# Low query parts against all 128 rows of the stacked keys in a stick-breaking attention

## The chip, the cores and the metric

The kernel runs on the 8 cores of one Trainium2 chip. Each core does one block of 128 tokens (its queries) over a window of 1024 tokens that ends with this block; tokens before the start of the sequence are zero and masked. The metric is the device time of the slowest core in microseconds, the median over several runs. The engines of a core are TensorE (PE, with its weight loads shown apart as PEld), VectorE (DVE), ScalarE (ACT), GpSimd (POOL) and SyncE (SP), which issues most DMAs.

## The reference, cut to what matters

A decoder layer: one input projection of the normed tokens feeds three groups of heads (an mLSTM with 4 heads of 128, stick-breaking attention with 4 heads of 64, cross-attention into 256 memory tokens with 4 heads of 64); each group is normed, gated, and all go through one output projection. The change touches the scores `z` of the stick-breaking group:

```
def stick_breaking_attention(q, k, v):
    ...
        z = jnp.einsum("bthd,bshd->bhts", qb, kb) * scale
        strict = jnp.arange(t1)[None, :] < (t0 + jnp.arange(Q_BLOCK))[:, None]
        sp = jax.nn.softplus(z)
        log_beta = z - sp
        log_1m = jnp.where(strict, -sp, 0.0)
        suffix = lax.cumsum(log_1m, axis=3, reverse=True) - log_1m
        a = jnp.where(strict, jnp.exp(log_beta + suffix), 0.0)
        outs.append(jnp.einsum("bhts,bshd->bthd", a, vb))
```

## The kernel before, in words

All work of a core is written out by hand, engine by engine; each engine runs its instructions in the written order and waits on semaphores. Products of full precision are made from parts of a narrower type, `F32R`: a value is split into a high part and a low part (value minus high), and high x high, low x high and high x low are added up in a PSUM bank.

TensorE's order sets the rest. After the keys, memory and values (`keys_of`, `features`, `tokens`, all through `product` at line 503), it interleaves, from about 76 us on, pieces of the mLSTM key projection (`key_part`, 8 matmuls of 512 columns each), the own queries (`own_queries`, lines 668 and 672) and the value projection (`token_part`) with the steps of the four stick-breaking heads:

- `sb_scores(h)`, lines 636, 637 and 639: the scores of head h for 128 queries and 1024 keys, in PSUM banks 4 and 5, 512 keys each;
- `sb_turn(h, part)`, line 649: eight transposes of the weights; `sb_values(h)`, line 657: their product with the values.

ACT reads the scores in `sb_keep(h)` (a sigmoid over 1024 columns, which awaits `z_done`) and in `sb_beta(h)` (which awaits the turns of the head before). DVE runs the cumulative product, `sb_scan(h)` (line 1386), and `sb_share(h)` (line 1392), the product of the two; `sb_turn(h, 0)` waits for that. ACT copies the turned weights (`sb_turned`). In between, DVE has conv taps (line 1371) and splits of weight panels (line 1218) in its written order, and ACT has splits, copies and a table load ahead of the first sigmoid. Memory scores (line 681) and the turn of memory weights (line 693) are small steps around head 0 and 1.

For the scores the keys of head h are stacked in one tile, `k_stack[:, h, :]`, 128 rows: the 64 rows `head_part(k, h)` hold the high parts, the other 64 the low parts, which a DMA moves there (`ks_moved`). The queries are turned with each head twice, one copy over the other, in bank 5 (`q_twice`, line 608); ACT copies them to `q_hi`, DVE writes the low parts `qs_lo` of all 128 rows in one instruction. So one matmul with `q_hi[:, h, :]` as the stationary tile gives high x (high + low). The second, line 637, adds low x high: it takes 64 rows of `qs_lo` and the 64 rows with the high parts of the keys. A bf16 matmul of the identity with a mask (line 639) ends the second bank.

The panels of weights are fetched by SP when `pj_done` (or `z_done`, `av_done`) says that TensorE is done with what was in their room.

Of the kernel before, what the change touches and what calls it, by code (L numbers as in the profile page):

```python
# [100 lines left out]
def hybrid_block(nc, x, x_t, gate_in, mem, mem_t, params, w_in, w_ks, w_vs, w_mem, w_out, g_post, out):  # L101
    with ExitStack() as ctx:
# [13 lines left out]
        def place(reg, name, shape, dt=F32):  # L116
            n = size[dt]
            for d in shape[1:]:
                n *= d
            t = nc.alloc_sbuf_tensor_at(name, shape, dt, offset=reg["at"])  # L120
            reg["at"] += -(-n // 64) * 64
            assert reg["at"] <= reg["end"], name
            return t

        def again(reg, skip=0):
            return {"at": reg["base"] + skip, "end": reg["end"]}
# [123 lines left out]
        qs_lo = place(again(r_sq), "qs_lo", [P, H, P], F32R)  # L250
# [25 lines left out]
        def bank(b, n=HALF, off=0, parts=P):  # L276
            return ps[0:parts, b * HALF + off:b * HALF + off + n]
# [68 lines left out]
        def head_part(t, h):  # L346

            return t[DA * (h % 2):DA * (h % 2) + DA]
# [128 lines left out]
        def _(pe):  # L477
# [147 lines left out]
            def sb_scores(h):  # L625
                if h == 0:
                    pe.wait_ge(p_ready, 1)
                else:
                    pe.wait_ge(k_ready, h)
                    pe.wait_ge(b_ready, h)  # L630
                pe.wait_ge(ks_high, h + 1)
                pe.wait_ge(ks_moved[h], 16)
                k = k_stack[:, h, :]
                for n in range(2):
                    keys = slice(HALF * n, HALF * n + HALF)
                    pe.matmul(bank(4 + n), q_hi[:, h, :], k[:, keys], start=True, stop=False)  # L636
                    pe.matmul(bank(4 + n), head_part(qs_lo, h)[:, h, :], head_part(k, h)[:, keys], start=False,  # L637
                              stop=(n == 0))
                pe.matmul(bank(5, P, HALF - P), identb[:, :], maskb[:, :], start=False, stop=True).then_inc(z_done, 1)

            def sb_turn(h, part):
# [151 lines left out]
            maxima_spread()  # L793
            key_part(0, 1, 0)
            sb_scores(0)
            mem_turn(0)
            key_part(0, 1, 1)
            key_part(0, 1, 2)
            key_part(1, 0, 0)
            sb_scores(1)  # L800
            mem_turn(1)
            key_part(1, 0, 1)
# [4 lines left out]
            own_queries(0)  # L807
            sb_values(0)
            sb_scores(2)
            own_queries(1)  # L810
            sb_turn(1, 0)
# [834 lines left out]
```

## Time and profile before

| | |
|---|---|
| median of 3 runs | 245.14 us (244.67 to 245.21) |
| profiled execution, its own time | 245.16 us |
| its span (first to last instruction, slowest core, core 6) | 243.4 us |
| spans of the 8 cores | 242.1 to 243.4 us |
| PE busy | 234.2 us (96%) |
| PEld busy | 208.1 us (85%) |
| DVE, ACT, POOL busy | 152.6 us, 121.2 us, 22.9 us |

The span is what the trace covers; 1.8 us of the execution's time lie outside it. Busy time is a sum over the whole span and says nothing of which wait ends last; the chain does.

### The profile page before, as it was taken

Reading aid. Unit: us, or ns where it says so; the run is one execution under the profiler, and the core shown is the slowest. Engines: PE = TensorE matmul, PEld = TensorE weight load, DVE = VectorE, ACT = ScalarE, POOL = GpSimd, SP = SyncE. Lnnn points to the kernel's source line nnn. Section 1 sums busy time; section 2 is a strip of 40 time slices with the busy share of each in tenths; the row PEclk is TensorE's granted clock in tenths of the full one; section 3 lists DMA queues with packets and bytes.
Section 4 is the critical chain, followed back from the end, with each engine's and each line's share of the span. In section 5 each row is a group of like instructions: output and inputs, shape, how many; then the busy total and the mean of one; then the engine's idle time right before and its main releaser. Section 6 shows DMA issues by size and latency. Waiting matters only on the chain.

```text
span 243.4 us, 3721 instructions; the slowest of 8 cores (242.1 to 243.4 us)
## 1 busy us (share of the span) xinstructions
PE 234.2 (96%) x1501; PEld 208.1 (85%) x1501; DVE 152.6 (63%) x231; ACT 121.2 (50%) x165; POOL 22.9 (9%) x34
## 2 busy tenths in 40 slices
PE   7999999998999999999999999999999999999990
PEld 7758899998988777988799999888889899998860
DVE  0477739348999639266978497449887993213413
ACT  3566796336573394255362882314437738440321
POOL 4000000000000000000000000000000006995000
PEclk9999999999999999999999999999999999999999
DMA  6999999996015730000196134700293799700002
GB/s 176 291 324 320 325 332 345 323 310 206 0 33 128 221 137 0 3 0 0 24 283 215 48 124 136 211 1 3 58 269 121 209 265 287 176 0 3 0 0 86
DMA packets 9664, 36.48 MB, mean 150 GB/s; under 512 B 1072, under 2 KB 3632, under 8 KB 7088
## 3 DMA queue, kind: packets, MB, share of 16 engines
q1 hardware_dynamic: 9360, 36.09, 48.8%
q10 hardware_dynamic: 288, 0.16, 0.3%
q8 instruction: 12, 0.20, 0.3%
q14 instruction: 4, 0.03, 0.0%
HBM read 34.68 MB, written 0.52 MB: 145 GB/s over the span
## 4 chain that ended last, share of the span: by engine, by line
PE 90%; DMA 5%; DVE 2%; SPq 1%; ACT 1%; issue 1%; DVEq 0%
PE ps L503 66%; DMA x_raw<-in_x_t 5%; PE ps L657 3%; PE ps L753 3%; PE ps L900 2%; PE ps L908 2%; PE ps L668 2%; PE ps L649 1%; PE ps L637 1%; PE ps L672 1%; PE ps L741 1%; PE ps L636 1%; SPq L385 1%; PE ps L701 1%; SPq L384 1%; DVE ht L1207 1%
## 5 line engine op out<-in xcount | busy, mean ns | idle before, releaser
L503 PE MATMUL ps<-ht,w 128*128 128x512 f32 x288 | 71.6, 398 | 0.7 <-ACT ht L935 0.5
L503 PE MATMUL ps<-w,ht 128*128 128x256 f32 (+1 forms) x480 | 71.8, 307 | 0.0
L503 PEld LDWEIGHTS ps<-w,ht 128*128 128x128 f32 x480 | 64.7, 191 | 3.8
L503 PEld LDWEIGHTS ps<-ht,w 128*128 128x128 f32 x288 | 52.3, 188 | 13.5 <-issue 1.9
L935 ACT ACTIVATE w<-w_raw_S 128x2048 fp32r<-128x2048 f32 (+2 forms) x18 | 27.5, 1528 | 15.1 <-DMA w_raw_S<-in_w_in 7.2
L1218 DVE TENSOR_TENSOR w<-w_raw_S,w 128x2048 fp32r<-128x2048 f32 x12 | 27.5, 2291 | 10.5 <-ACT w L935 9.8
L503 PE MATMUL ps<-wvs,ht 128*128 128x264 f32 x192 | 24.1, 286 | 0.8 <-DVEq L1264 0.8
L503 PEld LDWEIGHTS ps<-wvs,ht 128*128 128x128 f32 x192 | 23.6, 188 | 1.0 <-DVEq L1264 1.0
L935 ACT ACTIVATE sb_room<-ps 128x1024 f32<-128x1024 f32 (+1 forms) x16 | 12.6, 812 | 22.5 <-PE ps L649 16.2
L472 POOL TENSOR_TENSOR w<-w_raw_S,w 128x512 fp32r<-128x512 f32 x4 | 5.0, 1291 | 198.9 <-ACT w L935 198.9
L1207 DVE SCALAR_TENSOR_TENSOR ht<-x_raw,pt,ht 128x1024 fp32r<-128x1024 f32 (+1 forms) x9 | 10.4, 1164 | 12.4 <-ACT ht L935 12.4
L1444 DVE TENSOR_TENSOR kw<-ps,cols 128x512 f32<-128x512 f32 (+1 forms) x8 | 5.0, 624 | 14.9 <-PE ps L741 14.9
L1371 DVE SCALAR_TENSOR_TENSOR k_m<-k_m,pt 128x1023 f32<-128x1023 f32 (+2 forms) x9 | 11.5, 1282 | 1.5 <-ACT k_m L935 1.3
L935 ACT ACTIVATE ht<-x_raw,pt 128x1024 fp32r<-128x1024 f32 (+1 forms) x9 | 9.4, 1054 | 5.5 <-DMA x_raw<-in_x_t 5.2
L1386 DVE TENSOR_TENSOR_SCAN sb_room<-sb_room 128x1024 f32<-128x1024 f32 x4 | 9.2, 2290 | 4.7 <-ACT sb_room L935 4.7
L935 ACT ACTIVATE v_m<-ps,rsx 128x256 f32<-128x256 f32 x16 | 7.5, 470 | 7.0 <-PE ps L503 6.7
L1392 DVE TENSOR_TENSOR sb_room<-sb_room,sb_room 128x1023 f32<-128x1023 f32 x4 | 4.9, 1225 | 8.3 <-ACT sb_room L935 8.2
L472 POOL TENSOR_TENSOR ht<-x_raw,ht 128x512 fp32r<-128x512 f32 x8 | 10.0, 1299 | 0.0
L1200 DVE SCALAR_TENSOR_TENSOR ps<-xr 128x1024 f32<-128x1024 f32 x4 | 4.9, 1229 | 6.6 <-DMA xr<-in_x 6.3
L545 PE MATMUL ps<-ident 128*128 128x128 f32 x34 | 6.6, 381 | 1.6 <-POOL ident L447 1.6
L935 ACT ACTIVATE ps<-xr 128x1024 f32<-128x1024 f32 x4 | 4.1, 1029 | 7.7 <-DMA xr<-in_x 7.2
L935 ACT ACTIVATE w<-w_raw_K 128x2048 fp32r<-128x2048 f32 x3 | 5.8, 1918 | 4.3 <-DMA w_raw_K<-in_w_in 3.8
(226 smaller groups left out, 311.6 us busy)
## 6 DMA issues: line engine op xcount, KB each, us to landing
w_raw_S<-in_w_in SPq DMA_DIRECT2D x10, 1024.0 KB, 7.1
x_raw<-in_x_t SPq DMA_DIRECT2D x7, 512.0 KB, 11.0
w_raw_S<-in_w_mem_kv SPq DMA_DIRECT2D x2, 1024.0 KB, 19.2
xr<-in_x SPq DMA_DIRECT2D x2, 1024.0 KB, 27.9
xr<-in_x SPq DMA_DIRECT2D x1, 2048.0 KB, 19.7
w_raw_K<-in_w_in SPq DMA_DIRECT2D x2, 1024.0 KB, 9.5
w_raw_T<-in_w_in SPq DMA_DIRECT2D x2, 1024.0 KB, 7.6
x_raw<-in_w_out SPq DMA_DIRECT2D x2, 1024.0 KB, 7.7
```

What stands on the lines that cost most here:

```text
L472: ins = pool.tensor_tensor(lo[:, ks, :], raw[:, ks, :], hi[:, ks, :].bitcast(F32), ALU.subtract)
L503: last = pe.matmul(dst, stat(i, k), move(j, k), start=(n == 0), stop=(n == 3 * KT - 1))
L545: last = pe.matmul(bank(7, P), ident[:, :], ident[:, :], start=True, stop=True)
L657: last = pe.matmul(bank(7, DA, DA * h), share_of(h)[:, P * t:P * t + P], v_s[:, t, DA * h:DA * h + DA], start=(t == 0), stop=(t == NT - 1))
L753: last = pe.matmul(bank(5, VW, VW * i), kw[:, r % 2, 2 * j + i, :], v_m[p][:, t, i, :], start=(t == 0 and i == 0), stop=(t == OWN - 1 and ...
L935: return act.activation(dst, src, f, **kwargs)
L1200: chain(dve.scalar_tensor_tensor(out=ps[:, 6 * HALF:8 * HALF], in0=src, scalar=1.0, in1=src, op0=ALU.mult, op1=ALU.mult, accum_out=ssx[:, ...
L1207: dve.scalar_tensor_tensor(out=ht[:, 1, k, tok], in0=x_raw[:, k, tok], scalar=pt[:, PT_GPRE + k:PT_GPRE + k + 1], in1=ht[:, 0, k, tok].bit ...
L1218: dve.tensor_tensor(w_part(name, 1), w_raw(name), w_part(name, 0).bitcast(F32), ALU.subtract).then_inc(w_lo, 1)
L1371: ins = dve.scalar_tensor_tensor(out=o, in0=src[:, max(first - back, 0):width - back], scalar=w, in1=o, op0=ALU.mult, op1=ALU.add)
L1386: chain(dve.tensor_tensor_scan(keep[:, S - 1::-1], keep[:, S - 1::-1], keep[:, S - 1::-1], 1.0, ALU.mult, ALU.bypass))
L1444: dve.tensor_tensor(kw[:, r % 2, 0:2 * m, :].rearrange("p (t h) e -> p t h e", h=2), bank(4, 2 * m * P).rearrange("p (t h e) -> p t h e", ...
```

## The change

The second matmul of each half takes the whole tile of low queries and all 128 rows of the stacked keys, so that it adds low x (high + low) where it added low x high. Nothing else is changed.

```
                     pe.matmul(bank(4 + n), q_hi[:, h, :], k[:, keys], start=True, stop=False)
-                    pe.matmul(bank(4 + n), head_part(qs_lo, h)[:, h, :], head_part(k, h)[:, keys], start=False,
-                              stop=(n == 0))
+                    pe.matmul(bank(4 + n), qs_lo[:, h, :], k[:, keys], start=False, stop=(n == 0))
                 pe.matmul(bank(5, P, HALF - P), identb[:, :], maskb[:, :], start=False, stop=True).then_inc(z_done, 1)
```

## Rows read from the trace of the kernel before

**Rows 1.** The chain that ended last, share of the span by engine (page).
```profile
PE 90%; DMA 5%; DVE 2%; SPq 1%; ACT 1%; issue 1%; DVEq 0%
```

**Rows 2.** Groups by line and shape, PEld: busy us, mean ns; idle before and why.
```profile
L636 PEld LDWEIGHTS ps<-k_stack,q_hi 128*128 128x128 f32 x8 | 1.5, 188 | 1.0 <-issue 1.0
...
L637 PEld LDWEIGHTS ps<-k_stack,qs_lo 64*128 64x128 f32 x8 | 1.5, 183 | 2.2 <-issue 2.2
...
L639 PEld LDWEIGHTS ps<-maskb,identb 128*128 128x128 bf16 x4 | 0.4, 96 | 1.0 <-issue 1.0
```

**Rows 3.** Timeline of PEld, 88 to 96 us: start, duration, then idle before.
```profile
88.41 5.30 PEld L503 LDWEIGHTS ps<-ht,w 128*128 128x128 f32 x24
...
94.31 0.18 PEld L637 LDWEIGHTS ps<-k_stack,qs_lo 64*128 64x128 f32 x1 [0.37 <-issue]
...
95.57 0.10 PEld L639 LDWEIGHTS ps<-maskb,identb 128*128 128x128 bf16 x1 [0.24 <-issue]
```

**Rows 4.** The chain in order of time: start us, us, what.
```profile
79.96 1.13 PE ps L681 x8
81.10 2.04 PE ps L503 x8
...
86.55 0.24 PE ps L636
86.79 0.43 PE ps L637
87.22 0.43 PE ps L636
87.65 0.42 PE ps L637
88.07 0.16 PE ps L639
88.23 0.44 PE ps L693 x4
88.68 5.46 PE ps L503 x24
94.14 0.24 PE ps L636
...
95.81 0.44 PE ps L693 x4
...
106.14 0.28 PE ps L636
...
107.85 1.02 PE ps L668 x8
...
116.04 0.29 PE ps L636
...
117.77 2.85 PE ps L503 x16
...
225.81 4.09 PE ps L908 x18
```

**Rows 5.** Timeline, 84 to 126 us, ACT and DVE around heads 0 to 3.
```profile
87.08 1.28 ACT L1045 ACT_TABLE_LOAD   x1
...
88.38 1.94 ACT L935 ACTIVATE sb_room<-ps 128x1024 f32<-128x1024 f32 x2
...
104.21 1.23 DVE L1392 TENSOR_TENSOR sb_room<-sb_room,sb_room 128x1023 f32<-128x1023 f32 x1 [5.01 <-ACT sb_room L935]
...
116.16 3.92 DVE L1371 SCALAR_TENSOR_TENSOR k_m<-k_m,pt 128x1023 f32<-128x1023 f32 x3
...
119.99 2.28 DVE L1386 TENSOR_TENSOR_SCAN sb_room<-sb_room 128x1024 f32<-128x1024 f32 x1
...
125.05 1.23 DVE L1392 TENSOR_TENSOR sb_room<-sb_room,sb_room 128x1023 f32<-128x1023 f32 x1 [1.52 <-ACT sb_room L935]
```

**Rows 6.** Busy time by stretch: PE, PEld, DVE, ACT, POOL, then granted clock.
```profile
86.00:118.00 32.00, 32.00 (x185) 25.44 (x184) 19.68 (x17) 17.34 (x23) 0.00 (x0) 1.00 0.04 16
```

## The prediction

> **What bounds the kernel now.** Read the chain that ended last first. It gives 90% of the span to PE, 5% to DMA and 2% to DVE [rows 1]: after the load at the start, TensorE goes from one matmul to the next and hardly waits for anybody. So every step of TensorE in the middle counts at its full length, as long as what other engines hand it comes in time.
>
> The second view is the lines of PEld, the weight loads, at the three lines of the scores. L637, the line that is changed, is a load of 64 rows and has 2.2 us of idle time before its 8 loads; L636 has 1.0 before 8 and L639 1.0 before 4, all put down to "issue", which is to say that no other engine was awaited [rows 2]. Together 4.2 us in which the array got no weights.
>
> The third view, the timeline of PEld, shows where it lies. In the 24 products of the keys before head 1 the loads run as one piece of 5.30 us, each going in while an earlier matmul is running. Then come the scores: the 64-row load at 94.31 starts 0.37 us after the load before it, and the load of L639 at 95.57 starts after 0.24 us without a load [rows 3]. At each step between 128 rows and 64 the load waits until the matmul ahead of it is through.
>
> The fourth view, the chain in order of time, gives the price. A 128x512 matmul among its like costs 5.46 / 24 = 0.2275 us (L503 at 88.68), and 4.09 / 18 = 0.227 in L908, where the stationary tile changes at every matmul. In the scores the first one costs 0.24, and then 0.43, 0.43, 0.42, and 0.16 for the mask [rows 4]: from the second on 0.2 us more for the same 512 columns. The same step costs the same elsewhere: the 8 matmuls of L503 that follow the 64-row ones of L681 take 2.04 us [rows 4], where eight at 0.2275 would be 1.82, so one step back to 128 rows costs 0.22.
>
> **The change, part by part.** Removed: eight matmuls of 64x512 (four heads, two halves of the keys). Added: eight of 128x512, on the same columns, into the same banks, in the same places of the order. No instruction is added, no wait, no DMA, and nothing moves past anything. The extra rows bring in the product of the low query part with the low key part, which costs no columns; a matmul's time in the rows above goes with its columns, 0.2275 for 512. The operands are there already: the tile of low queries is written whole by one instruction, and the wait for the moved low keys stands ahead of the first matmul of the head as it is, since that one reads all 128 rows.
>
> What the scores take now, from the start of their first piece to the start of the piece that follows the mask [rows 4]: head 0, 88.23 - 86.55 = 1.68; head 1, 95.81 - 94.14 = 1.67; head 2, 107.85 - 106.14 = 1.71; head 3, 117.77 - 116.04 = 1.73. In all 6.79 us.
>
> What they take after it:
> The first matmul of a head already comes behind 128-row work and keeps its price. Its pieces are 0.24, 0.24, 0.28 and 0.29 [rows 4], in sum 1.05.
> The other three come behind 128 rows and cost 0.2275 each, as in L503 and L908: 12 x 0.2275 = 2.73. L908 is the nearest case, because there too high and low stationary tiles take turns on one moving tile. The far bound is the price of today, 0.42 to 0.43, and is the first rival.
> The mask (L639, bf16) now has its load exposed behind a 64-row matmul. No row shows it behind a 128-row one. From below, 128 of 512 columns are a quarter of 0.2275, or 0.06. From above it stays at 0.16. The four transposes that follow it take 0.44, so 0.11 each for 128 columns [rows 4], with a 128-row load going in behind every one, and that is the nearest row: I take 0.11, times four 0.44.
> Sum 1.05 + 2.73 + 0.44 = 4.22, and 6.79 - 4.22 = 2.57 us off TensorE's chain, some 0.64 per head. The bounds of the mask move it by 4 x 0.05 = 0.20 either way: 2.37 to 2.77.
>
> A rule of the Trainium skill speaks against this. "TensorE: Matmul & The Clock Gate", Part 3, section "The mechanism", says that a weight load overlaps with running matmuls only where the row groups differ. Loads of all 128 rows share every row group, so by that rule none of the new loads would be pulled ahead, the three matmuls would stay at 0.42, and the sum would be zero. The trace disagrees: the 24 loads of L503 are of 128 rows each and go in behind one another at 0.2275 per matmul.
>
> Does the 2.57 reach the end? ACT and DVE take the scores up. In head 0 ACT reads them at 88.38, and its table load ran from 87.08 for 1.28 us, up to 88.36 [rows 5]: the 0.64 of head 0 don't make this read earlier, because ACT is late then. That gives back nothing by itself: DVE stands idle 5.01 us before its product at 104.21, waiting for ACT [rows 5], which waits for TensorE's turns of that time, so the lag dies there. In head 3 DVE is late: three conv taps of 3.92 us in all from 116.16, and the scan at 119.99 follows them without an idle gap [rows 5]. They move with heads 0 to 2 only, by about 1.9 of the 2.57 us, so the scan lags by 0.64. The next product, at 125.05, had 1.52 us of idle time before it [rows 5], which takes that up. If this cover were gone, 0.64 would be lost at each place, 1.3 in all. DMA is no part of it: panels are fetched when TensorE has done with the room, so the fetches move with it.
>
> The profiled execution took 245.16 us, and the median of the runs shown is 245.14, so its sum can be taken over as it is: 245.16 - 2.57 = 242.6 us.
>
> **The rivals.**
> One, the change doesn't do what it says: the loads of the scores still aren't pulled ahead, for a reason of these tiles and not of their rows. For it: no row shows a load of the low queries over 128 rows. Against it: the first load of each head, from the same tiles over 128 rows, costs 0.24 in heads 0 and 1. The saving is then 0, time 245.1.
> Two, it is given back in part: ACT's table load in head 0 and DVE's conv taps in head 3 keep 0.64 each, as above, and what is left is 2.57 - 1.28 = 1.3, time 243.9; with one of the two, 243.2. For it: both are fixed work that starts before the earlier scores. Against it: the idle times of 5.01 and 1.52 us behind them.
>
> **How the numbers follow.** Forecast, the full saving, 0.88: 242.6, between 242.4 and 242.8 by the mask's bounds, and with the spread of the runs before (244.67 to 245.21, some 0.3 either way) 242.1 to 243.1. Given back in part, 0.06: 243.2 to 243.9. No effect, 0.04. Slower, 0.02. The range is to hold 8 in 10 and so needs the first case and a piece of the second: 242.0 to 243.4. A measurement of this kernel tells 0.2% (0.5 us) from no change. The forecast and the partial case both lie beyond that, 0.94 together, less 0.01 for a partial case that gives back nearly all: faster 0.93, same 0.05, slower 0.02.
>
> **What would show it.** In the profile after, L637 has loads of 128*128, and the idle time before the loads of L636, L637 and L639 falls from 4.2 us to the small gaps of dense work. In the chain, 3 matmuls per head go from 0.42 to about 0.23, and a head's scores from 1.7 to about 1.05. The mask's piece tells between 0.06 and 0.16. Scan and product of head 3 start some 1.9 and 2.6 us earlier, and TensorE's last matmul 2.6 earlier. It is wrong if pieces of 0.42 remain (rival one), if TensorE shows waits for ACT or DVE between 95 and 130 us (two), or if the granted clock drops (three).

## The result, and the profile after

The changed kernel takes 242.27 us (median; 241.93 to 242.36), against 245.06 us for the kernel before it in the same comparison: ratio 0.9887, 95% interval 0.9874 to 0.9899, so 2.8 us less. The forecast was 242.6 us. A second comparison gave 242.77 against 245.65, ratio 0.9882 (0.9866 to 0.9899). One execution of `grouped` (262.81 us) and one of `dose` (289.09 us), two of the experiments below, ran at a lower granted clock on some cores and are left out of what follows.

Line 638 of the changed kernel is line 639 of before; lines further down move by one as well. First the chain that ended last, on its slowest core, in order of time (start us, us, what), the counterpart of [rows 4]:

```profile
86.22 0.24 PE ps L636
86.46 0.23 PE ps L637
86.69 0.23 PE ps L636
86.92 0.24 PE ps L637
87.15 0.07 PE ps L638
87.22 0.44 PE ps L692 x4
87.67 5.48 PE ps L503 x24
93.15 0.24 PE ps L636
...
94.16 0.44 PE ps L692 x4
...
104.49 0.28 PE ps L636
...
105.54 1.02 PE ps L667 x8
...
113.73 0.29 PE ps L636
...
114.77 2.84 PE ps L503 x16
```

The second to fourth matmul of a head now cost 0.23 to 0.24, and the mask is down from 0.16 to 0.07. The heads take 1.00, 1.01, 1.05 and 1.04 us, in all 4.10, where they took 6.79: 2.69 us less. The matmuls around them kept their price (24 of L503 in 5.48, before 5.46).

Next the timeline of PEld from 87 to 95 us, the counterpart of [rows 3]: start, duration, and idle time before where there is any.

```profile
87.39 5.32 PEld L503 LDWEIGHTS ps<-ht,w 128*128 128x128 f32 x24
92.76 0.19 PEld L636 LDWEIGHTS ps<-k_stack,q_hi 128*128 128x128 f32 x1
92.99 0.19 PEld L637 LDWEIGHTS ps<-k_stack,qs_lo 128*128 128x128 f32 x1
93.23 0.19 PEld L636 LDWEIGHTS ps<-k_stack,q_hi 128*128 128x128 f32 x1
93.46 0.19 PEld L637 LDWEIGHTS ps<-k_stack,qs_lo 128*128 128x128 f32 x1
93.92 0.10 PEld L638 LDWEIGHTS ps<-maskb,identb 128*128 128x128 bf16 x1 [0.27 <-issue]
```

The four loads of the scores follow each other at the 0.23 us of a dense matmul; 0.19 of it is the load, and it lies under the matmul ahead. The matmuls' own records show the difference. Before, the record of the 64-row matmul starts together with its load (94.31, load in [rows 3]); after, its counterpart starts at 93.23, 0.24 us behind its load (92.99, above). Before, then after:

```profile
94.31 0.49 PE L637 MATMUL ps<-k_stack,qs_lo 64*128 64x512 f32 x1
...
93.23 0.40 PE L637 MATMUL ps<-k_stack,qs_lo 128*128 128x512 f32 x1
```

The groups of PEld by line and shape (busy, mean ns; idle before), against [rows 2]:

```profile
L637 PEld LDWEIGHTS ps<-k_stack,qs_lo 128*128 128x128 f32 x8 | 1.5, 190 | 0.3
L636 PEld LDWEIGHTS ps<-k_stack,q_hi 128*128 128x128 f32 x8 | 1.5, 189 | 0.3
L638 PEld LDWEIGHTS ps<-maskb,identb 128*128 128x128 bf16 x4 | 0.4, 95 | 1.1 <-issue 1.1
```

The idle time of PEld falls from 3.2 to 0.6 us at the two score lines and is still 1.1 us ahead of the mask. There it costs next to nothing: the mask's piece of the chain is 0.07 us, and 0.06 would be its share by columns. Idle time of PEld is a hint, and the price is read from the chain.

Last, ACT and DVE where the prediction looked for a lag, against [rows 5]:

```profile
86.75 1.28 ACT L1044 ACT_TABLE_LOAD   x1
...
88.04 1.94 ACT L934 ACTIVATE sb_room<-ps 128x1024 f32<-128x1024 f32 x2
...
102.56 1.23 DVE L1391 TENSOR_TENSOR sb_room<-sb_room,sb_room 128x1023 f32<-128x1023 f32 x1 [4.04 <-ACT sb_room L934]
...
113.85 3.92 DVE L1370 SCALAR_TENSOR_TENSOR k_m<-k_m,pt 128x1023 f32<-128x1023 f32 x3
...
117.68 2.29 DVE L1385 TENSOR_TENSOR_SCAN sb_room<-sb_room 128x1024 f32<-128x1024 f32 x1
...
122.04 1.23 DVE L1391 TENSOR_TENSOR sb_room<-sb_room,sb_room 128x1023 f32<-128x1023 f32 x1 [0.82 <-ACT sb_room L934]
```

ACT still comes to the first scores only at the end of its table load (88.03), and DVE's scan still follows its taps at once. Both lags end as forecast: DVE's idle time before its product in head 1 fell from 5.01 to 4.04, more than the 0.64 expected, in head 3 from 1.52 to 0.82, and neither came to zero.

From one execution to the next the load stage at the start shifts everything behind it: TensorE comes to its first gate sum (L591) at 75.5 to 76.6 us over the cores before and after. So this text uses a second measure besides the time, the stretch from that gate sum to TensorE's last group of matmuls, read from the chain of each core. Before it is 159.24 to 159.33 us on the eight cores, after 156.57 to 156.61. The median difference is 2.67, steadier than any whole time. The profiled execution fell by more, 245.16 to 241.93: on the slowest cores this stretch gives 2.75 of the 3.23, an earlier gate sum (76.60, 76.34) 0.26, the part behind 0.19, and the time outside the span 0.03.

### The profile page after: what moved, and what is told of

It reads as the page before. It is cut to its first block, busy times and chain, and to the rows that moved or that the text cites. A ratio compares the mean times of both kernels' runs of the same rounds, so it can differ in the third digit from the quotient of the medians.

```text
span 240.2 us, 3721 instructions; the slowest of 8 cores (239.0 to 240.2 us)
## 1 busy us (share of the span) xinstructions
PE 230.7 (96%) x1501; PEld 207.1 (86%) x1501; DVE 152.5 (63%) x231; ACT 121.0 (50%) x165; POOL 22.8 (10%) x34
## 4 chain that ended last, share of the span: by engine, by line
PE 90%; DMA 5%; SPq 2%; DVE 1%; ACT 1%; issue 0%; DVEq 0%
PE ps L503 67%; DMA x_raw<-in_x_t 5%; PE ps L656 3%; PE ps L752 3%; PE ps L899 2%; PE ps L907 2%; PE ps L667 2%; PE ps L648 1%; PE ps L671 1%; PE ps L740 1%; SPq L385 1%; PE ps L636 1%; PE ps L637 1%; PE ps L700 1%; SPq L384 1%; DVE ht L1206 1%
## 5 line engine op out<-in xcount | busy, mean ns | idle before, releaser
L503 PE MATMUL ps<-ht,w 128*128 128x512 f32 x288 | 71.8, 399 | 1.9 <-ACT ht L934 1.7
L503 PE MATMUL ps<-w,ht 128*128 128x256 f32 (+1 forms) x480 | 71.8, 307 | 0.0
L503 PEld LDWEIGHTS ps<-w,ht 128*128 128x128 f32 x480 | 64.7, 191 | 3.8
L503 PEld LDWEIGHTS ps<-ht,w 128*128 128x128 f32 x288 | 52.1, 188 | 15.2 <-DVE ht L1206 2.0
L1217 DVE TENSOR_TENSOR w<-w_raw_S,w 128x2048 fp32r<-128x2048 f32 x12 | 27.5, 2291 | 10.6 <-ACT w L934 9.9
L503 PE MATMUL ps<-wvs,ht 128*128 128x264 f32 x192 | 23.8, 285 | 0.0
L503 PEld LDWEIGHTS ps<-wvs,ht 128*128 128x128 f32 x192 | 23.6, 189 | 0.0
L656 PE MATMUL ps<-v_s,sb_room 128*128 128x64 f32 x64 | 7.6, 272 | 0.0
L656 PEld LDWEIGHTS ps<-v_s,sb_room 128*128 128x128 f32 x64 | 7.5, 192 | 0.1
```

Source lines behind the costliest of these rows:

```text
L503: last = pe.matmul(dst, stat(i, k), move(j, k), start=(n == 0), stop=(n == 3 * KT - 1))
L656: last = pe.matmul(bank(7, DA, DA * h), share_of(h)[:, P * t:P * t + P], v_s[:, t, DA * h:DA * h + DA], start=(t == 0), stop=(t == NT - 1))
L1217: dve.tensor_tensor(w_part(name, 1), w_raw(name), w_part(name, 0).bitcast(F32), ALU.subtract).then_inc(w_lo, 1)
```

## The experiments

Theory: the price lies on each change of the number of rows between one matmul and the next, because the weight load behind a change isn't hidden. Rivals: it lies on the 64-row load as such; it lies on the tiles; it goes with the length of the matmul; and, for the end, ACT or DVE give it back.

**after_again.** No edit.

> The changed kernel once more, beside the others of this call, so that they can be compared on one chip. Both theories expect what was measured already, a ratio to the kernel before near 0.9887, some 2.7 to 2.8 us less. In its chain the four heads of scores took 1.00, 1.01, 1.05 and 1.04 us, 2.69 us less than before; by the theory of the row changes that is the price of the 16 changes between 128 and 64 rows that are gone, 0.168 us each.

Measured: 242.77 us, ratio 0.9882 (0.9866 to 0.9899); 156.57 to 156.66 in the stretch of L591 to the last group. The result repeats.

**grouped.** The kernel before, in another order:

```
-                for n in range(2):
-                    keys = slice(HALF * n, HALF * n + HALF)
+                halves = [slice(HALF * n, HALF * n + HALF) for n in range(2)]
+                for n, keys in enumerate(halves):
                     pe.matmul(bank(4 + n), q_hi[:, h, :], k[:, keys], start=True, stop=False)
+                for n, keys in enumerate(halves):
                     pe.matmul(bank(4 + n), head_part(qs_lo, h)[:, h, :], head_part(k, h)[:, keys], start=False,
                               stop=(n == 0))
```

> The kernel before, with the two 64-row matmuls of a head side by side (high, high, low, low, mask), so that a head has 2 changes between 128 and 64 rows in place of 4 and still 2 loads of 64 rows. Theory (the price lies on the change of the row count between neighbours, 0.168 us each): 8 changes fewer, 1.35 us saved, 243.7 us, ratio 0.9945; in the chain the second low matmul costs about 0.23. Rival (the price lies on a load of 64 rows as such, whatever runs ahead of it): the same 8 loads stay late, nothing saved, 245.1 us, and the second low matmul costs 0.42.

Measured: 244.42 us, ratio 0.9951 (0.9931 to 0.997), so 1.2 us less than before, and the stretch is 157.71 to 157.83 us, about 1.45 less. The chain, head 1 (L636 high, L638 low, L640 mask):

```profile
94.43 0.47 PE ps L636 x2
94.90 0.65 PE ps L638 x2
95.55 0.16 PE ps L640
```

Two high matmuls cost 0.47, two low ones 0.65: one late load, not two. The same eight 64-row loads cost less because they have fewer changes around them. The rival of the load as such falls.

**all64.** The kernel before, with the high queries cut to 64 rows, which leaves out their product with the low keys:

```
-                    pe.matmul(bank(4 + n), q_hi[:, h, :], k[:, keys], start=True, stop=False)
+                    pe.matmul(bank(4 + n), head_part(q_hi, h)[:, h, :], head_part(k, h)[:, keys], start=True, stop=False)
```

> The kernel before, but the high queries too meet only the 64 rows of the high keys: four 64-row matmuls per head, each with another stationary tile than the one ahead. The product of the high queries and the low keys is left out. Theory: one change into 64 rows and one out of it per head, so about 1.0 + 2 x 0.168 = 1.35 us per head, 0.34 less than before, 1.35 us over all, 243.8 us; the matmuls inside cost about 0.23 each. Rival (a load of 64 rows is never pulled ahead): all four late, 1.69 us or more per head, 245.1 us or more.

Measured: 244.04 us in one execution; stretch 157.55 to 157.66 on the cores where TensorE didn't wait inside it. The chain, head 1:

```profile
94.22 0.43 PE ps L636
94.66 0.23 PE ps L637
94.89 0.23 PE ps L636
95.12 0.23 PE ps L637
95.35 0.16 PE ps L639
```

Only the first matmul, the one that comes behind 128 rows, pays 0.20. Behind each other 64-row matmuls with other stationary tiles cost 0.23, as dense as those of 128 rows. So 64 rows are no dearer; going to and fro is.

**dose.** The changed kernel, with changes put in elsewhere:

```
+                    rows = slice(0, DA) if dose and n > LOW and n % 2 else slice(0, P)
-                    last = pe.matmul(dst, stat(i, k), move(j, k), start=(n == 0), stop=(n == 3 * KT - 1))
+                    last = pe.matmul(dst, stat(i, k)[rows], move(j, k)[rows], start=(n == 0), stop=(n == 3 * KT - 1))
...
+                               dose=panel == "v_m0" and t < OWN)
```

> The changed kernel, with the price given back elsewhere: in the third pass of the first value projection (line 503, 256 columns, seven token blocks) every second matmul of eight takes only 64 of its 128 rows, which leaves out the other half of those low products. That is 28 matmuls of 64 rows and 56 changes of the row count. Theory (each change leaves the weight load of some 0.19 us uncovered, whatever the columns): 56 x 0.19 = 10.6 us more than the changed kernel, some 253 us, and such a pass of 8 goes from 0.96 to about 2.5 us. Rival (the price goes with the length of the matmul, 256 columns in place of 512): half of that, 5.3 us, some 248 us.

Measured: 255.72 us in the profiled execution, of which not all is the price. Core 4 kept its granted clock at 1.00 through the dosed stretch, and there L593 (L591 of the changed kernel) to the last group takes 167.38 us, 10.8 more than 156.58: 0.193 per change. The chain, core 4, first dosed block:

```profile
120.56 4.22 PE ps L504 x24
124.78 1.93 PE ps L658 x16
```

and the same place in after_again, core 4:

```profile
120.57 2.88 PE ps L503 x24
123.45 1.73 PE ps L656 x16
```

One block went from 2.88 to 4.22, and the group behind it pays for the eighth change, 1.93 for 1.73: 1.54 / 8 = 0.19 each, at 256 columns. At 512 it was 0.20. The price does not go with the columns; the theory's 10.6 was right. A 128-row load in this kernel lasts 0.188 to 0.19, and where the load behind the change is the short bf16 one (0.096), the price was 0.16 - 0.07 = 0.09. The ends of matmuls are modelled in the trace, so this split alone would not carry much, but the sum agrees: 12 changes at 0.193 and 4 at 0.09 make 2.68, and 2.67 was saved. So, as far as loads of two lengths can show it, the price goes with the load behind the change, and is about as long as it.

**heads03.** The change for heads 0 and 3 only:

```
+                    if h in (0, 3):
+                        pe.matmul(bank(4 + n), qs_lo[:, h, :], k[:, keys], start=False, stop=(n == 0))
+                    else:
...
```

> The change for heads 0 and 3 alone, the two in which the prediction saw ACT or DVE late by the saving. From the first gate sum to the last matmul the kernel before takes 159.25 us, the changed one 156.58. Theory (the lag dies in idle time behind it): half the saving, 1.34 us, so 157.9 us. Rival (given back where ACT's table load and DVE's conv taps are late): near 159.2.

Measured: stretch 157.89 to 157.98, 1.3 less than before, half of the saving. Nothing is given back, even with the saving in the two heads where ACT and DVE are late. The one time, 245.34 us, says little: its gate sums began late, at 76.3 to 78.5 us.

**padded.** The changed kernel, with the other few-row matmuls padded by zeros (the tile sizes and the zero fills are left out here):

```
-                pe.matmul(bank(6, H), ones[0:H, :], mdiag[:, :], start=True, stop=True)
-                pe.transpose(bank(6, H, H), mrow[:, 0, :], ident[0:H, 0:H])
+                pe.matmul(bank(6, H), ones[:, :], mdiag[:, :], start=True, stop=True)
+                pe.matmul(bank(6, H, H), mrow[:, 0, :], ident[:, 0:H], start=True, stop=True)
...
-                    last = pe.matmul(bank(4 + h % 2, NM, NM * (h // 2)), head_part(q_c, h)[:, h // 2, :],
-                                     head_part(k_c, h)[:, h // 2, :], start=True, stop=True)
+                    last = pe.matmul(bank(4 + h % 2, NM, NM * (h // 2)), q_c[:, h, :], k_c[:, h // 2, :], start=True, stop=True)
...
-            func(q_c[:, :, :].rearrange("p m t -> p (m t)"), bank(4, PW), ACT.Copy).then_inc(q_ready, 1)
+            for i in range(2):
+                func(head_part(q_c, i)[:, i::2, :], head_part(bank(4, PW), i).rearrange("p (m t) -> p m t", m=2),
+                     ACT.Copy).then_inc(q_ready, 1)
```

> The changed kernel, and the other few-row matmuls made 128 rows high by zeros: the memory scores (64 rows, L680 of the changed kernel) and the spread of the maxima (4 rows, L619 to L622). Theory: their changes of the row count cost as those of the scores did; the key pieces behind them took 2.04 and 2.05 us in place of 1.85, and with the changes into them four changes at 0.17 to 0.2 go: 0.6 to 0.8 us less than the changed kernel, ratio to the kernel before about 0.986. Rival (the price belongs to the narrow-type matmuls of the scores alone): nothing, 0.9887. Second rival: ACT's read of the first scores sets the time there, and TensorE gains but nothing reaches the end.

Measured: 243.37 us, ratio 0.9911 (0.9896 to 0.9926), against 0.9882 for after_again beside it: slower by some 0.6 us, where 0.6 to 0.8 faster was expected. The stretch says 156.80 on four cores, 0.2 more than after. On three others it is 156.94 to 157.17, with a piece of 1.85 to 1.97 for the memory scores, which on core 6 comes behind a wait of 0.12. On core 1, the slowest, TensorE waited for DVE in this stretch, and the chain doesn't pass the gate sum. The two profiled executions differ by 0.29 us (243.19 and 242.90); where the rest of the 0.6 lies is open. The chain of padded, core 0 (L685 memory scores, L624 to L627 maxima):

```profile
80.31 1.73 PE ps L685 x8
82.04 1.85 PE ps L508 x8
83.89 0.12 PE ps L624 x2
84.01 0.22 PE ps L625 x2
84.23 1.00 PE ps L627 x8
85.23 1.82 PE ps L508 x8
```

and of after_again, core 0:

```profile
79.92 1.06 PE ps L680 x8
80.99 2.04 PE ps L503 x8
83.03 0.31 PE ps L619 x2
83.34 0.06 PE ps L620
83.40 1.00 PE ps L622 x8
84.40 2.05 PE ps L503 x8
```

The changes did go: 2.04 to 1.85 and 2.05 to 1.82 behind both steps. But the memory scores, which are plain f32, rose from 1.06 to 1.73 with the rows: 0.67 more, against 0.19 and 0.23 saved behind the two steps and 0.03 in the maxima, which makes the 0.2 of the stretch. The theory held for the change and failed for the matmul itself. Not every f32 matmul pays for rows, though: the eight of the maxima (L622, L627) take 1.00 with 4 rows and with 128.

**mem_order.** To see why, the changed kernel with the memory scores in another order:

```
-                for h in range(H):
+                for h in (0, 2, 1, 3):
```

> The changed kernel, with the memory scores in the head order 0, 2, 1, 3 in place of 0, 1, 2, 3, so that neighbours use the same 64 rows and the same bank twice before they change to the other 64. Theory (in the order of before, neighbours on different 64 rows and different banks run side by side, which is why 128 rows of zeros and queries cost 1.73 where 64 rows cost 1.06): the eight matmuls now take more than 1.06, up to about 1.7 us, and the kernel 0.3 to 0.6 us more. Rival (a 64-row matmul of this kind is cheap by itself): 1.06 as before.

Measured: 242.71 us in one execution; stretch 156.56 to 156.65, as after, and the matmuls take no more than in the order of before (1.07 or 1.08 in the chain of six cores, 1.14 on cores 0 and 4, where before has 1.13 [rows 4]). That they run side by side is not why they are cheap; this theory falls. Why eight f32 matmuls of 256 columns cost 1.06 with 64 rows and 1.73 with 128 stays open. The narrow-type matmuls of the scores don't show it (0.23 either way in all64 and after).

**padded_max.** The changed kernel, with only the maxima padded (the first hunk of padded).

> The changed kernel, with the spread of the maxima alone (L619 to L622, 4 rows) made 128 rows high by zeros, and the memory scores left at 64 rows. In the run with both padded, the key piece behind the maxima fell from 2.05 to 1.82 and the maxima from 1.37 to 1.35. Theory: 0.25 us less than the changed kernel, from the first gate sum to the last matmul 156.3 us in place of 156.6, ratio to the kernel before about 0.987. Rival: within 0.05 of the changed kernel, since ACT's read of the first scores is fixed by its table load and something behind it is late.

Measured: 242.86 us, ratio 0.9881 (0.9847 to 0.9915): by whole times it can't be told from the changed kernel. The stretch is 156.35 to 156.43 on the eight cores, 0.2 less than after, as expected, and the key piece behind the maxima went from 2.05 to 1.85. It is the fastest version by that measure, and its gain is smaller than the shift of the load stage between executions.

## Why the prediction was right, point by point

- **TensorE sets the time there, and the end takes all of it.** Right: 2.69 us less in the scores of the profiled core, 2.67 less from the first gate sum to the last group, 2.8 in the times.
- **The price lies on the step between 128 and 64 rows.** Right, and shown from four sides: halving the changes (grouped), matmuls of 64 rows without changes between them (all64), half the heads (heads03), and 56 changes elsewhere (dose).
- **Three matmuls per head at 0.2275.** They take 0.23 to 0.24: 12 in 2.79 where 2.73 was forecast.
- **The mask at 0.11.** Mis-sized: it measured 0.07, near the lower bound of 0.06. That is 4 x 0.04 = 0.16 us more saved, less 0.06 for the matmuls, and makes 2.67 of the forecast 2.57, against 2.69 read. The four f32 transposes were not the nearest row; why the mask is cheaper is not shown, but its load takes half the time of the f32 loads of the scores (95 ns, 189 ns).
- **One price for all changes**, 0.168 on the average in the expectations, was too even: 0.19 to 0.20 where a long load follows, 0.09 ahead of the mask. So grouped saved 1.45, above the expected 1.35.
- **Lags of ACT and DVE die in their idle times.** Right in both places. Scan and product of head 3 start 2.31 and 3.01 us earlier, 2.05 and 2.75 if counted from the gate sum, where 1.9 and 2.6 were forecast.
- **The idle time of PEld would fall to small gaps.** Right at the two score lines, wrong at the mask: 1.0 us before, 1.1 after. The idle time there was no sign of a cost.
- **The rivals.** The first, no effect, would have needed pieces of 0.42; none is left. What the prediction held against it was weaker than it says: the first load of a head is of the high queries, `q_hi`, and not of the low ones. The rule that it set against the sum, from the Trainium skill ("TensorE: Matmul & The Clock Gate", Part 3, section "The mechanism"), that a load overlaps only where the row groups differ, doesn't hold here: the 128-row loads of the scores share all their row groups and were pulled ahead. The same section also lets a load for the background weight buffer go ahead, which the prediction left out. Another page of the Trainium skill names what was seen: "TensorEngine Tiling", section "Key Properties", says that changing the tiling mode drains the engine, and changing only the tile doesn't. The runs fit it (0.23 from tile to tile in all64) and add the price, 0.19 us at a long load. The third rival, a lower clock, stayed away: 1.00 from 86 to 118 us, as in [rows 6].

## What to carry to other kernels

Where a short contraction stands between full ones, look at the next weight load: each change of the row count costs about one uncovered load, here 0.19 us, at 256 columns as at 512. Fill the rows up if the data beside them does no harm, or put matmuls of one row count side by side. Price the fuller matmul first: in the narrow type 64 and 128 rows cost the same, in plain f32 the memory scores took 1.73 with 128 rows for 1.06 with 64, and there the padding lost.

## What the runs showed of the hardware

Behind the first row changes of dose the clock fell on some cores. On core 0 the first block with 64-row matmuls ends at 124.97 us. The granted clock is 1.00 up to 125.5 us, at its lower level (0.50, which is 1.2 GHz) from 126 to 132, a stretch without a 64-row load, and 1.00 again from 138 to 146, with six 64-row loads in it. In after_again no core's clock falls in these stretches. The stretches 118 to 124, 126 to 132 and 138 to 146 us of core 0 (busy PE, PEld, DVE, ACT, POOL; granted clock; DMA share, GB/s):

```profile
118.00:124.00 6.00, 6.00 (x46) 5.35 (x44) 5.11 (x6) 3.64 (x6) 0.00 (x0) 1.00 0.99 330
126.00:132.00 6.00, 6.00 (x30) 6.00 (x30) 4.58 (x4) 1.36 (x4) 0.00 (x0) 0.50 0.33 97
138.00:146.00 8.00, 8.00 (x51) 6.51 (x51) 3.87 (x7) 6.06 (x7) 0.00 (x0) 1.00 0.13 35
```

Core 0 took 170.36 us from gate sum to last group, core 4 with the same program and the full clock 167.38: 3.0 us more that go with the clock. Cores 2, 5 and 6 were like core 0, 3 like core 4, and 1 and 7 between (168.8 and 168.9). Why the clock fell on some cores, only once and not at the later blocks, is open. PE shows as busy all through all three rows; only the granted clock tells them apart.
